# Two-layer trunk with a mixture of experts: second norm done by tiles in the output projection's stage, TensorE transposes for the experts' rows, and one expert's weights in a buffer of their own

**Trace summary.** One profiled execution on the slowest core, in us unless ns is written; L12 is line 12 of the kernel. 1 busy time (PEld: TensorE's weight loads), 2 busy tenths in 40 slices (PEclk: granted clock), 3 DMA queues, 4 the chain that ended last, 5 costly groups with the idle time before them and its releaser, 6 DMA issues. The chain is left out here.

```text
span 1776.0 us, 19309 instructions
## 1 busy us (share of the span) xinstructions
PE 1370.7 (77%) x8016; PEld 754.1 (42%) x8016; DVE 530.5 (30%) x975; ACT 303.6 (17%) x712; POOL 216.8 (12%) x219
## 2 busy tenths in 40 slices
PE   4999998648987878778806999994698777877782
PEld 3544444324544444444403446642454444444440
DVE  1152324452222222222221375524332212222222
ACT  2123334210000000000001353401010000000000
POOL 0010010041211111111011001004011110111102
PEclk9999998858999999999957998996799999999996
DMA  9717649436999999999981222004499999999994
GB/s 342 270 53 280 237 121 398 170 122 252 424 425 425 425 425 424 426 425 422 395 308 42 107 95 50 1 24 146 179 425 423 426 424 426 425 425 424 426 405 161
DMA packets 114249, 524.14 MB, mean 295 GB/s; under 512 B 37196, under 2 KB 43020, under 8 KB 89584
## 3 DMA queue, kind: packets, MB, share of 16 engines
q1 hardware_dynamic: 84976, 497.51, 69.2%
q0 software_dynamic: 10752, 13.48, 2.3%
q10 hardware_dynamic: 18432, 11.88, 2.2%
HBM read 520.62 MB, written 23.15 MB: 306 GB/s over the span
## 5 line engine op out<-in xcount | busy, mean ns | idle before, releaser
L2240 PE MATMUL ps<-ring,e_xT 128*64 128x256 f32 x4096 | 497.8, 395 | 123.6 <-DMA ring<-in_moe_w_gate 63.5
L2240 PEld LDWEIGHTS ps<-ring,e_xT 128*64 128x64 f32 x4096 | 305.3, 136 | 338.3 <-issue 120.6
L2254 PE MATMUL ps<-ring,e_hidT 128*64 128x512 f32 x1024 | 233.8, 597 | 47.2 <-DMA ring<-in_moe_w_down 47.2
L2298 POOL DMA_INDIRECT expert_rows<-e_y,table x64 | 64.6, 1010 | 794.1 <-DVE e_y L2415 779.9
L2254 PEld LDWEIGHTS ps<-ring,e_hidT 128*64 128x64 f32 x1024 | 78.4, 136 | 158.2 <-issue 108.2
L2415 DVE COPY e_y<-ps 128x512 f32<-128x512 f32 x64 | 44.3, 692 | 305.1 <-PE ps L2254 305.1
L1017 PE MATMUL ps<-ring,hT 128*128 128x512 f32 (+1 forms) x288 | 120.8, 575 | 5.0 <-ACT hT L321 5.0
L2382 ACT ACTIVATE e_sig<-ps 128x256 f32<-128x256 f32 x64 | 24.6, 385 | 539.6 <-PE ps L2240 539.6
L2423 DVE RECIPROCAL e_sig<-e_sig 128x256 f32<-128x256 f32 x64 | 112.2, 1753 | 2.2
L2421 DVE TENSOR_SCALAR e_sig<-e_sig 128x256 f32<-128x256 f32 x64 | 18.9, 295 | 310.8 <-ACT e_sig L2382 310.8
L1867 PE MATMUL ps<-ring,odd_hT 128*128 128x512 f32 (+1 forms) x192 | 81.2, 585 | 1.5 <-ACT odd_hT L321 1.5
(11 more groups left out here) (322 smaller groups left out, 1262.1 us busy)
## 6 DMA issues: line engine op xcount, KB each, us to landing
ring<-in_moe_w_gate SPq DMA_DIRECT2D x64, 2048.0 KB, 26.8
ring<-in_moe_w_up SPq DMA_DIRECT2D x64, 2048.0 KB, 26.8
ring<-in_moe_w_down SPq DMA_DIRECT2D x64, 2048.0 KB, 27.0
ring<-in_ada_w SPq DMA_DIRECT2D x24, 2048.0 KB, 12.1
ring<-in_even_w_in SPq DMA_DIRECT2D x5, 2048.0 KB, 18.6
ring<-in_odd_w_in SPq DMA_DIRECT2D x3, 2048.0 KB, 26.5
rows<-expert_rows SPq DMA_DIRECT2D x12, 512.0 KB, 9.2
ring<-in_even_w_out SPq DMA_DIRECT2D x2, 2048.0 KB, 11.4
```

Of the source, the lines that this page charges most:

```text
L2240: ins = nc.tensor.matmul(T.ps[f * BLK:(f + 1) * BLK, bank, 0:FF // 2].rearrange("p (q b) -> p q b", b=2), mine, weights[:, c, f], start=(c ...
L2254: ins = nc.tensor.matmul(T.ps[n * BLK:(n + 1) * BLK, bank, :], mine, weights[:, j, n * HALF:(n + 1) * HALF], start=(j == 0), stop=(j == FC ...
L2298: nc.gpsimd.indirect_dma_start(out=T.y_dram, out_offset=plan.targets(done), in_=y[:, done % 2, :], in_offset=None, bounds_check=4 * TOK - ...
```

**Timings so far.**

| what | value |
|---|---|
| median of 3 runs | 1772.65 us |
| profiled execution: its own time, and its span | 1777.78 us, 1776.0 us |
| TensorE busy, share of the span | 1370.7 us, 77% |
| VectorE, ScalarE, GpSimd busy | 530.5, 303.6, 216.8 us |
| bytes moved by DMA | 524.14 MB, mean 295 GB/s |
| output projection of layer 0, layer 1 | from 328.8 us to 354.8 us; from 1162.8 us to 1206.0 us |
| router of layer 0: from 354.8 to 410.3 us | DMA busy 0.38, 107 GB/s; granted TensorE clock 0.56 |
| router of layer 1: from 1206.0 to about 1262 us | DMA busy 0.40, 139 GB/s; granted TensorE clock 0.58 |
| the ring's loads of experts' weights | 64 of each of gate, up and down, 2048 KB each, median 26.8 to 27.0 us from issue to landing |
| TensorE idle until an expert's weights landed | gate 63.5 us, up 139.3 us, down 47.2 us |

**Reference program.**

```python
x = x + g1 * (concatenated heads @ w_out)            # the output's stage
h = rmsnorm(x, norm2_g) * (1 + sc2) + sh2            # the experts' input
pg = softmax(h @ w_group + b_group)                  # 4 groups, top 1
el = h @ w_expert + b_expert                         # 32 experts, top 2 within the group
y = sum over the 2 experts: weight * ((silu(h @ w_gate[e]) * (h @ w_up[e])) @ w_down[e])
x = x + g2 * y
```

**Change tried.** The second norm moves into the output projection's stage, tile by tile: once a tile's residual is added, ScalarE takes the square sum and the reciprocal root, VectorE scales the row, TensorE turns it between two of the projection's products, and both engines write the modulated transpose to hT, which now lives for the whole layer. The router starts with hT at hand. GpSimd's modulated rows, and the loads of scale and shift, are gone: TensorE turns hT back into rows, ScalarE copies six halves of tiles out of PSUM and stores each. SyncE loads the three matrices of expert 16 in the router's stage, behind the router's narrow weights, into a buffer held beside the ring, and the ring carries 93 units per layer in place of 96. In layer 0 the partial sums of the projection lie in hT; other small buffers share room.

```diff
+HELD = N_EXP // 2
+
+
+def expert_order():
+
+    order = []
+    for e in range(N_EXP + 1):
+        if e < N_EXP:
+            order += [(e, 0), (e, 1)]
+        if e:
+            order.append((e - 1, 2))
+    return [unit for unit in order if unit[0] != HELD]
+
+
+EXPERT_AT = {unit: n for n, unit in enumerate(expert_order())}
+
+
 def expert_units(l):
 
-    units = []
-    for e in range(N_EXP):
-        units += [("expert", l, e, 0), ("expert", l, e, 1)]
-        if e:
-            units.append(("expert", l, e - 1, 2))
-    return units + [("expert", l, N_EXP - 1, 2)]
+    return [("expert", l, e, part) for e, part in expert_order()]
+
+
+N_RING_UNITS = 3 * (N_EXP - 1)
...
-def stage_output(T, l, mixT, mix, acc, states=None):
+def half_sum(hT, t, n):
+
+    return hT[:, 4 * n:4 * n + 4, t * P:(t + 1) * P]
+
+
+def by_chunk(row):
+
+    return row.rearrange("p (c k) -> p c k", c=4)
+
+
+def stage_output(T, l, mixT, hT, mix, states=None):
 
 
     nc = T.nc
-    halves = (0,) if acc is not None else (0, 1)
+    halves = (0,) if l == 0 else (0, 1)
     units = [T.at["out", l, half] for half in halves]
     with ExitStack() as ctx:
         part = T.sb(ctx, f"part{l}", [P, 2, 512])
         gate = T.sb(ctx, f"gate{l}", [P, 2, D])
+        h = T.sb(ctx, f"out_h{l}", [P, 2, D])
+        stat = T.sb(ctx, f"out_stat{l}", [P, 3, NT])
         loads, stored = T.counter("loads"), T.counter("stored_act")
         product, used, steps = T.counter("product"), T.counter("row_done"), T.counter("dve_done")
-        groups = [([mix[:, t, (4 * k + c) * P:(4 * k + c + 1) * P] for c in range(4)],
-                   mixT[:, 4 * k:4 * k + 4, t * P:(t + 1) * P], None) for t in range(NT) for k in halves if mix is not None]
+        squares, act_steps, rstd, row = T.counter("squares"), T.counter("act_done"), T.counter("rstd"), T.counter("rows")
+        groups = [([mix[:, t, c * P:(c + 1) * P] for c in range(4)], mixT[:, 0:4, t * P:(t + 1) * P], None)
+                  for t in range(NT) if mix is not None]
         turns = Turns(T, groups)
+        turns_x = Turns(T, [([h[:, t % 2, c::KC] for c in range(4 * n, 4 * n + 4)], hT[:, 4 * n:4 * n + 4, t * P:(t + 1) * P],
+                             (row, t + 1) if n == 0 else None) for t in range(NT) for n in range(2)], name="qk_turned", base=2)
+        modulated = Modulated(T, l, 1)
         block = ctx.enter_context(nc.Block())
 
         @block.sync
@@ -584,39 +615,60 @@
                         stored.sem, stored.adds(16))
                     act.dma_start(T.O["ml_n"][0, 0].rearrange("d h k -> k (d h)"), states[:, :, ML_D]).then_inc(
                         stored.sem, stored.adds(16))
+            for t in range(NT):
+                act.wait_ge(steps.sem, steps.at(2 * t + 2))
+                act.activation(hT[:, :, t * P:(t + 1) * P], T.x[:, t, :].rearrange("p (c n) -> p c n", c=KC),
+                               ACT.Square, accum_out=stat[:, 0, t:t + 1]).then_inc(squares.sem, squares.adds(1))
+                act.wait_ge(squares.sem, squares.now())
+                act.activation(stat[:, 1, t:t + 1], stat[:, 0, t:t + 1], ACT.Ln, scale=1.0 / D, bias=T.c("eps")).then_inc(
+                    act_steps.sem, act_steps.adds(1))
+                act.wait_ge(act_steps.sem, act_steps.now())
+                act.activation(stat[:, 2, t:t + 1], stat[:, 1, t:t + 1], ACT.Exp, scale=-0.5).then_inc(rstd.sem, rstd.adds(1))
+                modulated.copy_out(act, turns_x, hT, modulated.scalar, 0, 2 * t, 2 * t + 2)
+            if states is not None:
                 act.wait_ge(stored.sem, stored.at(32))
 
         @block.vector
         def _(dve):
-            turns.copy_out(dve, nc.vector.tensor_copy, 1)
-            dve.wait_ge(loads.sem, loads.at(16))
-            for e in range(2 * NT):
-                t, n = divmod(e, 2)
+            v = nc.vector
+
+            def update(t, n):
+                e = 2 * t + n
                 if e < 2 * NT - 1:
                     dve.wait_ge(product.sem, product.at(e + 1))
                 else:
                     dve.wait_ge(T.unit_used.sem, T.used_at(units[-1]))
-                cols, row = slice(n * 512, n * 512 + 512), part[:, e % 2, :]
+                cols, sums = slice(n * 512, n * 512 + 512), part[:, n, :]
                 src = T.ps[:, 4 + e % 4, :]
-                if acc is not None:
-                    nc.vector.tensor_tensor(row, src, acc[:, t, cols], ALU.add).then_inc(used.sem, used.adds(1))
+                if l == 0:
+                    v.tensor_tensor(by_chunk(sums), by_chunk(src), half_sum(hT, t, n), ALU.add).then_inc(used.sem, used.adds(1))
                     dve.wait_ge(used.sem, used.now())
-                    src = row
-                nc.vector.tensor_tensor(row, src, gate[:, min(t, 1), cols], ALU.mult).then_inc(used.sem, used.adds(1))
+                    src = sums
+                if e >= 2:
+                    dve.wait_ge(steps.sem, steps.at(e - 1))
+                v.tensor_tensor(sums, src, gate[:, min(t, 1), cols], ALU.mult).then_inc(used.sem, used.adds(1))
                 dve.wait_ge(used.sem, used.now())
-                nc.vector.tensor_tensor(T.x[:, t, cols], T.x[:, t, cols], row, ALU.add).then_inc(steps.sem, steps.adds(1))
-                if e >= 1:
-                    dve.wait_ge(steps.sem, steps.at(e))
+                v.tensor_tensor(T.x[:, t, cols], T.x[:, t, cols], sums, ALU.add).then_inc(steps.sem, steps.adds(1))
+
+            turns.copy_out(dve, v.tensor_copy, 1)
+            dve.wait_ge(loads.sem, loads.at(16))
+            for t in range(NT):
+                update(t, 0)
+                if t:
+                    modulated.copy_out(dve, turns_x, hT, modulated.vector, 1, 2 * t - 2, 2 * t)
+                update(t, 1)
+                dve.wait_ge(rstd.sem, rstd.at(t + 1))
+                if t >= 2:
+                    dve.wait_ge(turns_x.done.sem, turns_x.done.at(2 * (t - 1)))
+                v.tensor_scalar(h[:, t % 2, :], T.x[:, t, :], stat[:, 2, t:t + 1], None, ALU.mult).then_inc(row.sem, row.adds(1))
+            modulated.copy_out(dve, turns_x, hT, modulated.vector, 1, 2 * NT - 2)
 
         @block.tensor
         def _(pe):
-            turns.tensor(pe)
-            turns.wait_all(pe)
-            per = 1 if acc is None else 2
-            for u in units:
-                pe.wait_ge(T.landing(u), T.landed_at(u))
-            for e in range(2 * NT):
-                t, n = divmod(e, 2)
+            per = 2 if l == 0 else 1
+
+            def multiply(t, n):
+                e = 2 * t + n
                 if e >= 4:
                     pe.wait_ge(used.sem, used.at((e - 4) * per + 1))
                 for k, u in enumerate(units):
@@ -628,6 +680,17 @@
                     ins.then_inc(product.sem, product.adds(1))
                 else:
                     ins.then_inc(T.unit_used.sem, T.unit_used.adds(len(units)))
+
+            turns.tensor(pe)
+            turns.wait_all(pe)
+            for u in units:
+                pe.wait_ge(T.landing(u), T.landed_at(u))
+            for t in range(NT):
+                multiply(t, 0)
+                if t:
+                    turns_x.tensor(pe, 2 * t - 2, 2 * t)
+                multiply(t, 1)
+            turns_x.tensor(pe, 2 * NT - 2)
...
-def stage_mlstm(T, z, mixT, mix, acc, gates, c0):
+def stage_mlstm(T, z, mixT, mix, hT, gates, c0):
...
-                act.copy(acc[:, t, part * 512:(part + 1) * 512], T.ps[:, FILL_BANK, :]).then_inc(filled.sem, filled.adds(1))
+                act.copy(half_sum(hT, t, part), by_chunk(T.ps[:, FILL_BANK, :])).then_inc(filled.sem, filled.adds(1))
...
-def stage_router(T, l, plan):
+def stage_router(T, l, hT, plan):
 
 
 
@@ -1906,11 +1967,8 @@
     R = N_GRP + N_EXP
     with ExitStack() as ctx:
         sb = lambda name, shape: T.sb(ctx, f"r{l}_" + name, shape)
-        scale, shift = sb("scale", [P, 2, D]), sb("shift", [P, 2, D])
-        h, hT = sb("h", [P, NT, D]), sb("hT", [P, KC, TOK])
-        h_halves = sb("h_halves", [P, NT, 2, HALF])
+        rows = sb("rows", [P, 3, HALF])
...
@@ -1948,55 +2003,33 @@
                                  (bias[:, 0:N_GRP], spread(I["moe_b_group"][l])),
                                  (bias[:, N_GRP:], spread(I["moe_b_expert"][l]))):
                     sp.dma_start(dst, src).then_inc(loads.sem, loads.adds(16))
-                for dst, src in ((scale[:, :, :], spread(T.mod_dram[l, :, 4 * D:5 * D])),
-                                 (shift[:, :, :], spread(T.mod_dram[l, :, 3 * D:4 * D]))):
-                    sp.dma_start(dst, src).then_inc(rows_in.sem, rows_in.adds(16))
+                for part in range(3):
+                    sp.dma_start(plan.held_unit(part), T.expert_source(l, HELD, part)).then_inc(plan.held_in.sem, plan.held_in.adds(16))
 
         @block.scalar
         def _(act):
-            for t in range(NT):
-                if t >= 1:
-                    act.wait_ge(squares.sem, squares.at(t))
```

(192 more changed lines are left out.)

20 lines of the change are left out of this document (1 added, 19 removed).

**Estimate beforehand.** The prediction took DMA, busy 0.99, to bound the experts' stages. From 1772.65 us it took 30 us for the experts' stages and added 4 us for the routers: 1746.5 us, between 1739 and 1758 us.

**Effect.** Faster: a run takes 1.0% less time than it did.

| | before | after |
|---|---|---|
| median | 1772.65 us | 1754.14 us (3 runs, 1753.03 to 1756.46) |
| ratio of the paired runs | | 0.9898, 95% interval 0.9882 to 0.9914 |
| profiled execution, its time and span | 1777.78, 1776.0 us | 1756.46, 1754.7 us |

A forecast was written before the change was run, and what follows sets the result against it.

The forecast's parts named there:

- 30 us gained: Experts' stages: one expert's 6.29 MB, 15.1 us at 417 GB/s, moves into each router; 15 us gained per layer.
- 4 us lost in the two routers: Both routers and the stages ahead of them: together about +4 us, taken off the experts' stages' gain.
- 4 to 6 us later: Router's product: starts 4 to 6 us later, 18 us in place of 12 to 14.
- 6.5 us given back: Router: four VectorE steps no longer run beside GpSimd's four passes, which gives back about 6.5 us.
- 2 us of stores: Router: six row stores share DMA with the held load, ahead of ScalarE's exponentials and TensorE's ranks; 2 us or so.
- 0 to +4: Each router: the sum of its losses and gains, put at 0 to +4 us.
- two tiles' transposes between the products: Output's stage: two tiles' transposes go between the products, 1.94 us per eight, about 4 us.
- the last tile's tail: End of the output's stage: last tile's square, scale, transpose and copy add about 7 us behind the last residual.

**Why the prediction was right, and where it was 8 us short.**

The forecast was 1746.5 us in a range of 1739 to 1758 us; 1754.1 us were measured. Its sum was 30 us gained less 4 us lost in the two routers. Its own terms come to less than that loss: 4 to 6 us later, 6.5 us given back and 2 us of stores make -0.5 to +1.5 us for a router, not 0 to +4, and so 1742 to 1746 us. By its terms it was 8.5 to 12.5 us short; the 4 us lie above all that its terms give and rest on no row.

**The held expert pays, as forecast.** The step was: an experts' stage is DMA-bound, so 6.29 MB fewer at 417 GB/s make each 15 us shorter, 30 us in all. In the traces the stages are 14.5 and 13.8 us shorter. With all 96 loads of experts' matrices of a layer back in the ring of six slots and everything else of the change left, the kernel took 1772.3 us, no different from the kernel before (ratio 0.9992, 95% interval 0.9982 to 1.0002). That is the main cause of the outcome: the three loads of one expert brought in the router, where DMA was busy 0.38 to 0.40, in place of the experts' stage, where it is busy 0.99. Without them the rest of the change gains and loses the same.

**The routers gave back about what was forecast, by two larger terms of opposite sign.** The step was 6.5 us for each router from VectorE steps that no longer stand beside GpSimd, and 2 us lost to row stores. With nothing held, the stretch from the router's product to the first expert fell from 43.3 and 45.7 us to 35.9 and 33.2 us, by 7.4 and 12.5 us; in layer 1 five steps had taken 2.0 to 2.4 us each, where the forecast counted four. The stretched steps themselves account for 6.8 of the 7.4 us and 9.8 of the 12.5 us; no run puts GpSimd's rows back alone. The lines of the kernel before, layer 0 (start, length, engine, line, operation):

```profile
382.04 2.36 POOL L1997 TENSOR_TENSOR r_h_halves<-r_h,r_shift 128x1024 f32<-128x1024 f32 x1
382.23 2.28 DVE L2048 TENSOR_TENSOR r_left<-r_logit,r_chosen_g 128x96 f32<-128x96 f32 x1
```

VectorE's 96-element step ends 0.11 us after GpSimd's instruction (382.23 + 2.28 against 382.04 + 2.36); in the changed kernel, without GpSimd beside it, the same step took 0.26 us. The Trainium skill, page "SBUF — State Buffer", section "SBUF: two separate sides", says that a VectorE operation with two SBUF inputs and a GpSimd one that reads SBUF take the shared port pair as an exclusive lock, for the whole instruction; the trace agrees. With the held loads in the router 3.1 and 6.6 us of it went back: a row store landed in 3.5 us at the median and in up to 6.6 us beside them, and in 2.0 us at the median without them, there are three row buffers for six stores, and the fourth copy waited 3.74 and 4.68 us in place of 0.46. Of the 6.6 us, 1.4 are the router's own product at a lower granted clock (0.65 against 0.78), not shown to come from the loads. The 2 us of the forecast were too few, the 6.5 us too few as well, and the two nearly cancel, which is luck: together the two routers gained 10.2 us behind their product, where 9 us were forecast.

**The mis-sized term is the norm in the output's stage.** The step was: two tiles' transposes between the products add 4 us and the last tile's tail 7 us, so that the router's product starts 4 to 6 us later. In layer 1 it starts 2.3 us later. In layer 0 it starts 15.9 us later, and that error of 10 to 12 us is more than the whole miss of 7.6 us. The forecast took the transposes for work that fits between the products, and asked only for their length. But the transposes of a tile wait for its norm: residual, square, table load, Ln, table load, Exp, scale. In layer 0 one product of 3.4 us stands between the tile's last product and its transposes, in layer 1 one of 6.9 us. TensorE stood 3.9 us before both, 7.8 us; the same 48 matmuls took about 3.4 us longer (31.9 us less 5.1 us of transposes, against 23.4), at a granted clock of 0.78 against 0.89 over the stage; the transposes inside took 3.1 us, and the tail behind the last product grew by 8.5 us. Together that is 22.8 us more in the stage, which took 48.7 us in place of 26.0. The norm's place in the router gave back only 6.9 us, since the narrow weights' load, hidden under it before, then stood bare for 5.4 us.

The slower matmuls come with the waits. After TensorE had stood for 3.9 us its granted clock was 0.50, the lower of its two levels (1.2 and 2.4 GHz), in the first 2.6 us of the product that followed, and eight matmuls took 5.29 us. With the transposes behind both products, or with the root on GpSimd, TensorE stood for 0.5 to 1.7 us between products, the clock stayed at 1.00 behind these waits, eight matmuls took 3.60 us (read with the root on GpSimd), and the 48 matmuls took 23.5 and 23.4 us (27.8 less 4.3, and 27.7 less 4.3 us of transposes), as in the kernel before. So in both runs the whole 3.4 us went with the waits.

Three runs show that this chain is what costs. With the norm and its transposes back at the head of the router, the root taken by GpSimd as in the kernel before, and all else of the change kept, the kernel took 1733.1 us, 21 us less. With the transposes put behind both products of the next tile, 1744.8 us, and the waits fell to 0.5 and 1.2 us. With the norm left in the output's stage and the root taken by GpSimd in place of two table loads with Ln and Exp, 1745.5 us, and the waits fell to 1.7 us. So of the 21 us about 9 can be had by the root alone; no run moves the norm back with its table loads. The last two gained in layer 0 almost alone (under 1 us in layer 1). The root on GpSimd shortened layer 1's output stage too, but the router's product then waited longer for the narrow weights, 8.6 us from the stage's start in place of 6.4.

The table loads were in none of the forecast's terms. Each took 1.28 us here, six of them in each output's stage (the second tile's, layer 0, begin at 355.78 and 357.39 us). The Trainium skill, page "ScalarE: Activation LUTs", section "What ACT_TABLE_LOAD costs", has 1283 ns for the load itself, and the trace agrees; the drain of about 1.38 us that it adds is not seen here, where the next activation starts 0.01 us behind the load (355.78 + 1.28 to 357.07) and the load itself 0.03 us or less behind the instruction before it.

What the parts come to, by the two profiled executions, which are 21.3 us apart: experts' stages -28.3 us; routers behind their product -10.2 us, which would be 9.7 us more by the run without the held loads; norm by tiles +18.1 us ahead of the product; the rest -1 us. The medians are 18.5 us apart; the 2.8 us between the two lie within the spread of single executions (the kernel before ran in 1769.3 to 1777.9 us beside the experiments).

What stays open: why the router's product in layer 1 ran at a granted clock of 0.65 in the changed kernel and of 0.78 in the one without held loads, which is 1.4 us; and how the 12.5 us of layer 1 divide beyond the 9.8 us that the stretched steps account for.

**What to carry to other kernels.**

Where one stage is DMA-bound and the next to it leaves DMA idle, bytes moved from the one to the other can be worth nearly their full transfer time (here 13.8 to 14.9 us of 15.1 for a stage); look then at what else uses DMA there, since its stores get slower by the same loads. Work put between two products of a busy engine costs its own length only if its input is ready: compare the chain behind that input (every step on the other engines, table loads too) with the length of the product that is to cover it, for each layer by itself, and count that the work behind a wait can be slower too (here 3.4 us behind 7.8 us of waits). And a stage's opening work can be what hides its loads; if the work moves away, the loads have to move too.

**What the runs showed of the hardware that was not expected.**

- Small DMA issues on one engine's queue were held up while another engine's queue had large ones under way: eight issues on ScalarE's queue, 24 KB each, took 4.55 us in the changed kernel and 21.14 us right beside three 2 MB loads issued by SyncE (the held expert's, issued at the head of the experts' stage).
- DMA was nearly idle for the first 10 us of layer 1's experts' stage: busy 0.09 from the first gather's issue at 1253.74 us to the first ring load at 1263.94 us. Three 2 MB loads issued in that gap made the layer's experts only 6.4 us longer, where the same bytes carried by the ring cost 14.9 us (with all experts of a layer in the ring).
- A wait of TensorE can cost more than its length: in the output's stage of layer 0 the granted clock was 0.50 behind two waits of 3.9 us and 1.00 behind waits of 0.5 to 1.7 us, and the 48 matmuls of the stage took 26.8 us in the first case and 23.4 to 23.5 us in the second.
